# A gated-convolution and RG-LRU layer on eight cores: four sums of squares in four column quarters, their inverse roots spread through DRAM, and the gates of units 0 to 8 as 64 by 64 products

## The chip, the cores and the metric

The kernel runs on one Trainium2 chip, on 8 cores, each of which computes one of the 8 sequences of the batch; the cores exchange nothing. The metric is device microseconds of the slowest core. Before the change: 967.96 us, the median of 3 runs (967.92 to 968.32). TensorE multiplies matrices, DVE (VectorE) and ScalarE work element by element, POOL (GpSimd) does small jobs and issues the weight loads, and SP issues most of the other DMAs.

## The reference

```python
def reference(x, ln_g, w_in, conv_w, lru_conv_w, lru_conv_b, w_a, b_a, w_i, b_i,
              lam, conv_out_g, lru_out_g, w_out, final_g):
    xn = rms_norm(x, ln_g)
    proj = jnp.einsum('bsd,de->bse', xn, w_in)
    b_gate, c_gate, x_conv, g_conv, x_lru, g_lru = jnp.split(proj, splits, axis=-1)
    y_conv = b_gate * causal_depthwise_conv(c_gate * x_conv, conv_w)          # width 3
    y_conv = headwise_rms_norm(y_conv, 8, conv_out_g) * jax.nn.silu(g_conv)   # heads of 128
    u = causal_depthwise_conv(x_lru, lru_conv_w) + lru_conv_b                 # width 4
    r = sigmoid(u @ w_a per head + b_a);  i = sigmoid(u @ w_i per head + b_i) # heads of 64
    log_a = 8.0 * r * log_sigmoid(lam)
    h_t = exp(log_a_t) * h_{t-1} + sqrt(-expm1(2 * log_a_t)) * (i_t * u_t)
    y_lru = headwise_rms_norm(h, 16, lru_out_g) * jax.nn.silu(g_lru)          # heads of 64
    return rms_norm(x + jnp.concatenate([y_conv, y_lru], -1) @ w_out, final_g)
```

The width is 1024, a sequence has 4096 positions, and each of the six parts of proj has 1024 columns (8 blocks of 128). The code above is cut and in part put in words. rms_norm divides by the root of the mean square (plus 1e-6).

## The kernel before

A sequence is worked off in 4 stretches m of 1024 positions, and each stretch in 8 blocks j of 128 channels. One pair (m, j) is a unit u = 8 m + j, 32 in all. Channels lie on the partitions, positions along the row. A unit has six projections of two halves each (512 positions), called X (input of the LRU), XC, GL, GC, CC and BB. Each half is 8 matmuls of 128 by 128 by 512 into one of the PSUM banks 0 to 3, in the order of `ORDER` (units 9 to 31), `ORDER1` (units 1 to 8) or `ORDER0`. A projection can begin only when the one four places earlier has been read from its bank: `proj` (L423) waits for that reader. So XC half 0 of unit u+1 waits for the first `mul_b` of unit u, which reads BB half 0.

From unit 9 on, each unit also makes one block of 128 output rows (`out_half`, L519, two halves of 16 matmuls); units 1 to 8 have the projections alone. Output blocks 23 to 31 are left for after unit 31. The banks 4 to 7 are shared in turn by output halves, norms and gates (`aux`, L199).

What the other engines do in a unit, in their written order:

- ScalarE copies X (`copy_x`, `tap_x`), squares h of the unit before (`sq_h`, L744), makes the inverse roots of the norms by Ln and Exp (`ln_c`, `exp_c`, `ln_l`, `exp_l`, L749 to L769), copies XC, makes SiLU of GL and GC, the tanhs of the gates (`tanh_r`, `tanh_i`), the square of an x row and of an output row (`square_row`, L636), then Exp, Ln, Exp, Exp for the decay (`mult`, `decay`) and the square of y (`sq_y`).
- DVE: `add_out` of the output halves, `gate_c`, three `tap_u` (the width-4 convolution), `gate_l` (h times SiLU), `cast_u` (u to bf16 into `lUH`, what the gate products read), `final_c` and `final_l` of the unit before (SiLU-gated value, times gain, times inverse root, into Y), `mk_xn` (a normalised row block), `iu` (needs the last tanh), two `mul_c`, three `tap_c`, `final_out`, two `mul_b`, `drive`, `scan`. In units 1 to 8 `gate_l`, `mk_xn` and `final_l` stand between the two `mul_c`.
- The sums of squares over a head are products on TensorE: `norm_conv` (L500) multiplies the square of y by a 128 by 128 block of ones, so that each of the 128 partitions gets the head's sum, and `norm_lru` (L505) the square of h by a matrix with two 64 by 64 blocks of ones. With two halves each that is four matmuls of 512 columns. All four results stand spread over all partitions.
- The gates (`gate`, L479) take block-diagonal weights, two heads of 64 in a block. Units 0 to 8 take them as full 128 by 128 products with zeros off the diagonal, four a unit. From unit 9 (`by_block`) each is a pair of 64 by 64 products; half 1 is read from partitions exchanged in pairs (`gwx`, and two more casts in `cast_u`), so that four products lie on the four quadrants of the array.
- SP's queue is one written order for each unit: `transpose_x` (a DMA transpose of a row block), `load_x`, `store_out`, `load_r`. POOL's: small copies, two powers, `cast_w` (the weights of the unit after next, 1.5 MB) when BB is done, in units 0 to 7 `load_wout`.

## Time and profile before

| | |
|---|---|
| median of 3 runs | 967.96 us |
| the profiled execution: span of the slowest core (the other cores 965.2 and more) | 968.1 us |
| TensorE busy | 947.6 us, 98% |
| TensorE weight loads (beside the matmuls) | 427.4 us, 44% |
| DVE busy | 773.1 us, 80% |
| ScalarE busy | 761.7 us, 79% |
| POOL busy | 146.0 us, 15% |
| granted TensorE clock over the span, by core | 0.997 to 0.999 |

The profile comes from one execution on the slowest core. Busy shares are means over stages with different limits; the timeline of one engine in one unit shows which wait ends last. A matmul of 512 columns is listed with 379 ns, but the next one starts 216 ns after it, since they are pipelined.

### The profile page before, as it was taken

To read this page: it belongs to the slowest core of one execution; us is meant where nothing else is said; L and a number is where in the kernel's file an instruction comes from. 1 tells how busy PE (TensorE), PEld (TensorE's weight loads), DVE (VectorE), ACT (ScalarE), POOL (GpSimd) and SP (SyncE) were. 2 spreads that over 40 slices of the span, in tenths; PEclk is the share of its full clock that TensorE was granted. 3 is DMA by queue.
4 is the path that set the end of the run, shared out by engine and by line. 5 is a ranking of instruction groups with operands and counts; after the bars stand their busy time and mean duration, and the time that the engine had idled before them with its cause. 6 is when DMAs were issued, how large, how long until landed. Compare 5 with 4: busy or idle time off the path is not lost.

```text
span 968.1 us, 16378 instructions; the slowest of 8 cores (965.2 to 968.1 us)
## 1 busy us (share of the span) xinstructions
PE 947.6 (98%) x4560; PEld 427.4 (44%) x4560; DVE 773.1 (80%) x825; ACT 761.7 (79%) x1053; POOL 146.0 (15%) x274
## 2 busy tenths in 40 slices
PE   5999999999999999999999999999999999999997
PEld 3444444444444444444444444444444444444443
DVE  4699999998888878888878888878877877877644
ACT  5699999998877778877778877778777778777522
POOL 1222222221111111121111111111000011000000
PEclk9999999999999999999999999999999999999999
DMA  8787676777445565445565445554234453330342
GB/s 264 157 153 146 126 134 134 132 151 150 94 108 115 109 142 132 100 108 119 111 142 124 102 112 115 115 120 97 72 84 88 109 109 83 73 86 22 110 174 109
DMA packets 47464, 114.48 MB, mean 118 GB/s; under 512 B 28177, under 2 KB 28305, under 8 KB 43538
## 3 DMA queue, kind: packets, MB, share of 16 engines
q0 software_dynamic: 6624, 53.48, 32.8%
q1 hardware_dynamic: 40322, 59.59, 19.8%
q8 instruction: 41, 0.67, 0.3%
q14 instruction: 45, 0.37, 0.1%
q10 hardware_dynamic: 432, 0.37, 0.1%
HBM read 143.83 MB, written 16.78 MB: 166 GB/s over the span
## 4 chain that ended last, share of the span: by engine, by line
PE 95%; DMA 1%; ACT 1%; issue 1%; DVE 0%; SPq 0%; POOL 0%; ACTq 0%; DVEq 0%; POOLq 0%
PE ps L447 67%; PE ps L539 23%; PE ps L508 1%; PE ps L503 1%; DMA Y<-x 1%; PE ps L494 1%; PE ps L497 1%; ACT junk L652 0%; SPq L249 0%; PE ps L460 0%; POOL sti L344 0%; DVE cB L943 0%; ACT l L736 0%; ACT sti L658 0%; DVE cB L949 0%
## 5 line engine op out<-in xcount | busy, mean ns | idle before, releaser
L447 PE MATMUL ps<-xnT,wbuf 128*128 128x512 bf16 x3056 | 677.9, 379 | 0.9 <-ACT l L683 0.5
L447 PEld LDWEIGHTS ps<-xnT,wbuf 128*128 128x128 bf16 x3056 | 296.9, 98 | 365.8 <-issue 12.7
L539 PE MATMUL ps<-wout,Y 128*128 128x512 bf16 x1024 | 229.0, 379 | 0.0
L539 PEld LDWEIGHTS ps<-wout,Y 128*128 128x128 bf16 x1024 | 100.2, 98 | 120.8
L908 DVE SCALAR_TENSOR_TENSOR l<-l,PAR,l 128x1024 f32<-128x1024 f32 x96 | 123.0, 1281 | 10.2 <-ACT l L683 3.7
L1040 DVE TENSOR_TENSOR xr<-ps,xr 128x512 f32<-128x512 f32 x56 | 38.5, 690 | 89.0 <-PE ps L539 89.0
L764 ACT ACTIVATE l<-ps,epsb 128x512 f32<-128x512 f32 x64 | 42.1, 696 | 73.0 <-PE ps L508 73.0
L349 POOL TENSOR_TENSOR sto<-sto,mhalf 128x1 f32<-128x1 f32 x31 | 30.5, 985 | 375.3 <-DVE sto L1012 375.3
L943 DVE SCALAR_TENSOR_TENSOR cB<-cA,PAR,cB 128x1024 f32<-128x1024 f32 x64 | 82.1, 1282 | 6.3 <-POOL cA L371 3.0
L994 DVE TENSOR_TENSOR_SCAN l<-l,HS 128x1024 f32<-128x1024 f32 x32 | 75.2, 2351 | 7.2 <-DVE l L986 7.2
L754 ACT ACTIVATE cA<-ps,epsb 128x512 f32<-128x512 f32 x64 | 40.5, 687 | 31.5 <-PE ps L503 31.5
L703 ACT ACTIVATE cSG<-ps 128x512 f32<-128x512 f32 x64 | 38.2, 596 | 28.5 <-PE ps L447 28.3
L980 DVE SCALAR_TENSOR_TENSOR l<-l,l 128x1024 f32<-128x1024 f32 x32 | 39.1, 1223 | 24.3 <-ACT l L718 24.3
L652 ACT ACTIVATE junk<-xin 128x1024 bf16<-128x1024 f32 x28 | 30.6, 1094 | 22.9 <-DVE xin L1040 22.9
L710 ACT ACTIVATE l<-ps,PAR 128x512 f32<-128x512 f32 x64 | 45.1, 706 | 2.0 <-PE ps L497 2.0
L683 ACT ACTIVATE l<-ps,PAR 128x512 f32<-128x512 f32 x64 | 46.3, 776 | 0.0
L344 POOL TENSOR_TENSOR sti<-sti,mhalf 128x1 f32<-128x1 f32 x24 | 28.7, 1198 | 115.1 <-DVE sti L1006 115.1
L986 DVE TENSOR_TENSOR l<-l 128x1024 f32<-128x1024 f32 x32 | 39.1, 1221 | 6.1 <-ACT l L730 5.0
L949 DVE TENSOR_TENSOR cB<-ps,cB 128x512 f32<-128x512 f32 x64 | 41.2, 685 | 3.2
L697 ACT ACT_TABLE_LOAD x32 | 41.1, 1283 | 3.4 <-PE ps L447 2.9
L929 DVE TENSOR_TENSOR cA<-ps,cB 128x512 f32<-128x512 f32 x64 | 41.7, 682 | 1.0 <-PE ps L447 0.9
L967 DVE SCALAR_TENSOR_TENSOR Y<-cSG,PAR,cA 128x1024 bf16<-128x1024 f32 x32 | 41.0, 1282 | 0.7
(95 smaller groups left out, 1044.8 us busy)
## 6 DMA issues: line engine op xcount, KB each, us to landing
wbuf<-w_in_r POOLq DMA_DIRECT2D x30, 1536.0 KB, 14.0
xin<-x SPq DMA_DIRECT2D x28, 512.0 KB, 4.2
xr<-x SPq DMA_DIRECT2D x28, 512.0 KB, 13.1
out<-xr SPq DMA_DIRECT2D x27, 512.0 KB, 3.0
Y<-x SPq DMA_DIRECT2D x8, 512.0 KB, 11.6
wout<-w_out_r POOLq DMA_DIRECT2D x8, 512.0 KB, 15.0
l<-w_in_r SPq DMA_DIRECT2D x4, 512.0 KB, 14.0
out<-xin SPq DMA_DIRECT2D x4, 512.0 KB, 2.7
```

Of the source, the lines that this page charges most:

```text
L447: last = h.matmul(b, lhsT=wbuf[s][:, kk, k, :], rhs=xnT[m % 2][:, k, half(i)], start=(k == 0), stop=(k == NK - 1))
L539: last = h.matmul(bank[b], lhsT=y_block(m, t, c), rhs=wout[:, c, half(i)], start=(c == 0), stop=(c == 15))
L683: h.activation(out=l2[u % 2][:, half(i)], in_=pbank(u, "X", i), func=AF.Identity, scale=PW(j, P_LW + 3), bias=PW(j, P_LB)).then_inc(a_U, 1)
L697: h.activation(out=l5[u % 2][:, half(i)], in_=pbank(u, "GL", i), func=AF.Silu).then_inc(a_SL, 1)
L710: h.activation(out=l3[:, half(i)], in_=bank[abank("R", n)], func=AF.Tanh, scale=0.5, bias=PW(u % 8, P_BAH)).then_inc(a_TR, 1)
L764: h.activation(out=l4[:, half(i)], in_=bank[abank("NL", n)], func=AF.Ln, scale=1.0 / 64, bias=epsb[:]).then_inc(a_LL, 1)
L908: h.scalar_tensor_tensor(out=b[:], in0=l1[:, 3 - k:TS + 3 - k], scalar=PW(j, P_LW + 3 - k), in1=b[:], op0=ALU.mult, op1=ALU.add).then_inc( ...
L929: h.tensor_tensor(out=cA[:, 2 + i * H:2 + (i + 1) * H], in0=pbank(u, "CC", i), in1=cB[:, half(i)], op=ALU.mult).then_inc(v_CX, 1)
L943: h.scalar_tensor_tensor(out=cB[:], in0=cA[:, 2 - k:TS + 2 - k], scalar=PW(j, P_CW + 2 - k), in1=cB[:], op0=ALU.mult, op1=ALU.add).then_in ...
L949: h.tensor_tensor(out=cB[:, half(i)], in0=pbank(u, "BB", i), in1=cB[:, half(i)], op=ALU.mult).then_inc(v_Y, 1)
L967: h.scalar_tensor_tensor(out=y_of(m, 0, j), in0=tiles8(cSG[u % 2][:]), scalar=PW(j, P_CG), in1=tiles8(cA[:, 0:TS]), op0=ALU.mult, op1=ALU. ...
L994: h.tensor_tensor_scan(out=l2[u % 2][:], data0=l3[:], data1=l4[:], initial=HS[:, j:j + 1], op0=ALU.mult, op1=ALU.add).then_inc(v_H, 1)
```

## The change

The four norm products become one group, `norms`. Each gives 32 columns of the array (a quarter), reads one half of the square of y or of h, and writes 32 partitions of one bank. Partitions 0 to 63 then hold the convolution head's sum for the two halves, each 32 times over, and 64 to 127 the sums of the two LRU heads, each 16 times over (with the weight 2, so that one scale of 1/128 serves all). ScalarE makes the inverse roots of all four with one Ln and one Exp of 512 columns (`rstd_norms`) into `R4`. SP writes `R4` to a DRAM tensor and reads its rows back, each onto as many partitions as need it: two rows into `RC` for `final_c`, and the rest in two DMAs into the unit's `l2` for `final_l` (`spread_norms`, first in each of SP's units). `final_c` and `final_l` move behind `iu`; `gate_l` of units 1 to 8 moves to where `final_c` was. The gates of units 0 to 8 are made as those of the later ones, so that `cast_u` has three casts there too. `xn` has one buffer in place of two (with `lUH` for the odd ones of the first eight), the squares' unused output goes to `cY2`, and the waits follow.

```diff
+    rstd_d = dr("rstd", [128, H], F32, kind="Internal")
...
@@ -201,11 +199,9 @@
         if out_of(u) is not None:
             aux.append(("O", 2 * out_of(u)))
         if 1 <= u <= NU:
-            aux += [("NC", 2 * u - 2), ("NC", 2 * u - 1)]
+            aux.append(("N", u - 1))
         if out_of(u) is not None:
             aux.append(("O", 2 * out_of(u) + 1))
-        if 1 <= u <= NU:
-            aux += [("NL", 2 * u - 2), ("NL", 2 * u - 1)]
         if u < NU:
             aux += [("R", 2 * u), ("R", 2 * u + 1), ("I", 2 * u), ("I", 2 * u + 1)]
...
+    def spread_norms(h, u):
+
+        if not 0 <= u < NU:
+            return
+        l2u = l2[u % 2]
+        row = lambda r: bass.AP(rstd_d.tensor, r * H, [[0, 128 if r == 0 else 64], [32 * H, 2], [1, H]])
+        halves = lambda ap: ap.rearrange("p (a t) -> p a t", t=H)
+        h.wait_ge(a_RN, u + 1)
+        if u >= 1:
+            h.wait_ge(d_RC, 16 * u)
+            h.wait_ge(d_RL, 32 * u)
+        h.dma_start(out=rstd_d, in_=R4[:]).then_inc(d_N, 16)
+        h.wait_ge(d_N, 16 * (u + 1))
+        if u >= 1:
+            h.wait_ge(v_NC, u)
+        h.dma_start(out=halves(RC[:]), in_=row(0)).then_inc(d_RC, 16)
+        h.wait_ge(v_HM, u + 1)
+        h.wait_ge(p_HS, u + 1)
+        h.wait_ge(a_H2, u + 1)
+        for two in range(2):
+            h.dma_start(out=halves(l2u[two * 64:(two + 1) * 64, :]), in_=row(64 + 16 * two)).then_inc(d_RL, 16)
...
+            spread_norms(h, u - 1)
             transpose_x(h, u + 8)
             load_x(h, u + 10)
             if u == 2:
...
     def halo_a(h, u):
         m, j = divmod(u, 8)
         if u >= 1:
-            h.wait_ge(v_NC, u)
+            h.wait_ge(v_CV, 3 * u)
...
     def gate(h, u, gi, i):
 
         kind = "RI"[gi]
         b = aux_free(h, kind, 2 * u + i)
-        if u == 0:
-            h.wait_ge(v_gw, 2)
         h.wait_ge(v_U, 4 * u + 4)
-        if by_block(u):
-            if i == 1:
-                h.wait_ge(v_gw, 4)
-                h.wait_ge(v_UX, 2 * (u - 8))
-            last = None
-            for two in range(2):
-                chans, rows = slice(two * 64, (two + 1) * 64), slice((two ^ i) * 64, (two ^ i) * 64 + 64)
-                w = gw[rows, gi, u % 8, chans] if i == 0 else gwx[rows, gi, u % 8, :]
-                last = h.matmul(bank[b][chans, :], lhsT=w, rhs=lUH[rows, half(i)], start=True, stop=True)
-            last.then_inc((e_R, e_I)[gi], 1)
-            return
-        h.matmul(bank[b], lhsT=gw[:, gi, u % 8, :], rhs=lUH[:, half(i)], start=True, stop=True).then_inc(
-            (e_R, e_I)[gi], 1)
-
-    def norm_conv(h, u, i):
-        b = aux_free(h, "NC", 2 * u + i)
+        if i == 0 and u == 0:
+            h.wait_ge(d_gw, 16)
+        if i == 1:
+            if u == 0:
+                h.wait_ge(v_gw, 2)
+            h.wait_ge(v_UX, 2 * (u + 1))
+        last = None
+        for two in range(2):
+            chans, rows = slice(two * 64, (two + 1) * 64), slice((two ^ i) * 64, (two ^ i) * 64 + 64)
+            w = (gw, gwx)[i][rows, gi, u % 8, :]
+            last = h.matmul(bank[b][chans, :], lhsT=w, rhs=lUH[rows, half(i)], start=True, stop=True)
+        last.then_inc((e_R, e_I)[gi], 1)
+
+    def norms(h, u):
+
+        b = aux_free(h, "N", u)
         h.wait_ge(a_Y2, u + 1)
-        h.matmul(bank[b], lhsT=ones[:], rhs=cY2[:, half(i)], start=True, stop=True).then_inc(e_NC, 1)
-
-    def norm_lru(h, u, i):
-        b = aux_free(h, "NL", 2 * u + i)
         h.wait_ge(a_H2, u + 1)
-        h.matmul(bank[b], lhsT=blk[:], rhs=lUH[:, half(i)], start=True, stop=True).then_inc(e_NL, 1)
+        last = None
+        for j in range(4):
+            last = h.matmul(bank[b][j * 32:(j + 1) * 32, :], lhsT=nrm[:, j // 2, :],
+                            rhs=(cY2, lUH)[j // 2][:, half(j % 2)], start=True, stop=True)
+        last.then_inc(e_N, 1)
 
...
+                proj(h, u, 4)
                 if u == 1:
-                    h.wait_ge(d_nrm, 32)
-                norm_conv(h, u - 1, 0)
-                norm_conv(h, u - 1, 1)
-                proj(h, u, 4)
-                norm_lru(h, u - 1, 0)
-                norm_lru(h, u - 1, 1)
+                    h.wait_ge(d_nrm, 16)
+                norms(h, u - 1)
                 proj(h, u, 5)
                 proj(h, u, 6)
                 proj(h, u, 7)
                 gate(h, u, 0, 0)
                 gate(h, u, 0, 1)
                 gate(h, u, 1, 0)
+                gate(h, u, 1, 1)
                 proj(h, u, 8)
-                gate(h, u, 1, 1)
...
-            if 1 <= u <= NU:
-                norm_conv(h, u - 1, 0)
-                norm_conv(h, u - 1, 1)
             if 1 <= u < NU:
                 proj(h, u, 3)
+            if 1 <= u <= NU:
+                norms(h, u - 1)
             if out_of(u) is not None and out_of(u) not in (NG - 8, NG - 7):
                 out_half(h, out_of(u), 1)
-            if 1 <= u <= NU:
-                norm_lru(h, u - 1, 0)
-                norm_lru(h, u - 1, 1)
...
         if u >= 2 and i == 0:
-            h.wait_ge(a_H2, u - 1)
-            h.wait_ge(v_HM, u - 1)
-            h.wait_ge(p_HS, u - 1)
+            h.wait_ge(v_NL, u - 1)
...
     def sq_y(h, u):
         h.wait_ge(v_Y, 2 * u + 2)
         if u >= 1:
-            h.wait_ge(e_NC, 2 * u)
+            h.wait_ge(e_N, u)
+        h.wait_ge(a_SQ, sq_before(u))
         h.activation(out=cY2[:], in_=cB[:], func=AF.Square).then_inc(a_Y2, 1)
...
+    def rstd_norms(h, u):
+
+        h.wait_ge(e_N, u + 1)
+        if u >= 1:
+            h.wait_ge(d_N, 16 * u)
+        h.activation(out=R4[:], in_=bank[abank("N", u)], func=AF.Ln, scale=1.0 / 128, bias=epsb[:]).then_inc(a_LN, 1)
+        h.wait_ge(a_LN, u + 1)
+        h.activation(out=R4[:], in_=R4[:], func=AF.Exp, scale=-0.5).then_inc(a_RN, 1)
...
                 sq_h(h, u - 1)
-                ln_c(h, u - 1, 0)
-                ln_c(h, u - 1, 1)
                 copy_xc(h, u, 0)
-                exp_c(h, u - 1)
-                ln_l(h, u - 1, 0)
                 copy_xc(h, u, 1)
-                ln_l(h, u - 1, 1)
+                rstd_norms(h, u - 1)
                 square_row(h, "in", u + 9)
-                exp_l(h, u - 1)
                 silu_l(h, u, 0)
...
             if 1 <= u <= NU:
                 sq_h(h, u - 1)
-                ln_c(h, u - 1, 0)
-                ln_c(h, u - 1, 1)
-                exp_c(h, u - 1)
-                ln_l(h, u - 1, 0)
-                ln_l(h, u - 1, 1)
             if 1 <= u < NU:
                 copy_xc(h, u, 0)
             if 1 <= u <= NU:
-                exp_l(h, u - 1)
+                rstd_norms(h, u - 1)
...
     def cast_u(h, u):
         h.wait_ge(v_U, 4 * u + 3)
         if u >= 1:
-            h.wait_ge(e_NL, 2 * u)
-        if not by_block(u):
-            h.tensor_copy(out=lUH[:], in_=l2[u % 2][:]).then_inc(v_U, 1)
-            return
+            h.wait_ge(e_N, u)
         h.tensor_copy(out=lUH[:, half(0)], in_=l2[u % 2][:, half(0)]).then_inc(v_U, 1)
         for two in range(2):
...
     def final_c(h, u):
         m, j = divmod(u, 8)
-        h.wait_ge(a_RC, u + 1)
+        h.wait_ge(d_RC, 16 * (u + 1))
         h.wait_ge(v_YM, u + 1)
         y_free(h, u)
         h.scalar_tensor_tensor(out=y_of(m, 0, j), in0=tiles8(cSG[u % 2][:]), scalar=PW(j, P_CG),
-                               in1=tiles8(cA[:, 0:TS]), op0=ALU.mult, op1=ALU.mult).then_inc(v_NC, 1)
+                               in1=tiles8(RC[:]), op0=ALU.mult, op1=ALU.mult).then_inc(v_NC, 1)
 
     def final_l(h, u):
         m, j = divmod(u, 8)
-        h.wait_ge(a_RL, u + 1)
+        h.wait_ge(d_RL, 32 * (u + 1))
         h.wait_ge(v_HM, u + 1)
         y_free(h, u)
         h.scalar_tensor_tensor(out=y_of(m, 1, j), in0=tiles8(l5[u % 2][:]), scalar=PW(j, P_LG),
-                               in1=tiles8(l4[:]), op0=ALU.mult, op1=ALU.mult).then_inc(v_NL, 1)
+                               in1=tiles8(l2[u % 2][:]), op0=ALU.mult, op1=ALU.mult).then_inc(v_NL, 1)
...
                 tap_u(h, u, 3)
-                final_c(h, u - 1)
+                gate_l(h, u - 1)
                 cast_u(h, u)
                 mul_c(h, u, 0)
-                gate_l(h, u - 1)
                 stat_in(h, u + 9)
                 mk_xn(h, u + 8)
-                final_l(h, u - 1)
                 mul_c(h, u, 1)
                 tap_c(h, u, 0)
                 tap_c(h, u, 1)
                 iu(h, u)
+                final_c(h, u - 1)
                 tap_c(h, u, 2)
+                final_l(h, u - 1)
                 mul_b(h, u, 0)
                 mul_b(h, u, 1)
...
-            if 1 <= u <= NU:
-                final_c(h, u - 1)
-                final_l(h, u - 1)
...
                 tap_c(h, u, 0)
             if out_of(u) is not None and out_of(u) != LAST:
                 final_out(h, out_of(u))
+            if 1 <= u <= NU:
+                final_c(h, u - 1)
             if u < NU:
                 tap_c(h, u, 1)
                 tap_c(h, u, 2)
+            if 1 <= u <= NU:
+                final_l(h, u - 1)
+            if u < NU:
                 mul_b(h, u, 0)
                 mul_b(h, u, 1)
...
+    nrm = np.ones((128, 2, 32), f32)
+    nrm[:, 1] = 2.0
+    nrm[:64, 1, 16:] = 0.0
+    nrm[64:, 1, :16] = 0.0
```

## Rows read from the trace of the kernel before

**Rows 1.** the page's busy shares: us, share of the span, instructions

```profile
PE 947.6 (98%) x4560; PEld 427.4 (44%) x4560; DVE 773.1 (80%) x825; ACT 761.7 (79%) x1053; POOL 146.0 (15%) x274
```

**Rows 2.** the list of waits: total us, times, longest us

```profile
PE ps L447 <- ACT l L683: 0.5, 1, 0.5
```

**Rows 3.** timeline of TensorE, units 18 to 19: start, us, instruction, count

```profile
505.74 5.34 PE L447 MATMUL ps<-xnT,wbuf 128*128 128x512 bf16 x24
...
511.01 0.40 PE L494 MATMUL ps<-lUH,gw 64*64 64x512 bf16 x2
...
511.25 0.38 PE L494 MATMUL ps<-lUH,gw 64*64 64x512 bf16 x2
...
511.57 13.99 PE L447 MATMUL ps<-xnT,wbuf 128*128 128x512 bf16 x64
...
525.40 3.62 PE L539 MATMUL ps<-wout,Y 128*128 128x512 bf16 x16
```

**Rows 4.** timeline of DVE in unit 18; brackets: idle before, releaser

```profile
508.52 0.42 DVE L918 CAST lUH<-l 128x512 bf16<-128x512 f32 x1
...
509.88 1.28 DVE L967 SCALAR_TENSOR_TENSOR Y<-cSG,PAR,cA 128x1024 bf16<-128x1024 f32 x1
...
511.08 1.28 DVE L975 SCALAR_TENSOR_TENSOR Y<-l,PAR,l 128x1024 bf16<-128x1024 f32 x1
...
514.25 1.23 DVE L980 SCALAR_TENSOR_TENSOR l<-l,l 128x1024 f32<-128x1024 f32 x1 [0.64 <-ACT l L718]
...
518.95 2.67 DVE L943 SCALAR_TENSOR_TENSOR cB<-cA,PAR,cB 128x1024 f32<-128x1024 f32 x2 [0.22 <-POOL cA L371]
...
521.72 1.29 DVE L949 TENSOR_TENSOR cB<-ps,cB 128x512 f32<-128x512 f32 x2
```

**Rows 5.** timeline of ScalarE in unit 18

```profile
511.81 0.69 ACT L710 ACTIVATE l<-ps,PAR 128x512 f32<-128x512 f32 x1
...
512.86 1.29 ACT L718 ACTIVATE l<-ps,PAR 128x512 f32<-128x512 f32 x2
```

**Rows 6.** timeline of TensorE at the start of units 1 and 9

```profile
51.77 3.61 PE L447 MATMUL ps<-xnT,wbuf 128*128 128x512 bf16 x16 [0.36 <-DVE cB L949]
...
233.88 3.62 PE L539 MATMUL ps<-wout,Y 128*128 128x512 bf16 x16
```

**Rows 7.** timeline of DVE in units 3 and 4

```profile
119.45 1.22 DVE L986 TENSOR_TENSOR l<-l 128x1024 f32<-128x1024 f32 x1 [0.52 <-ACT l L730]
...
130.37 0.68 DVE L929 TENSOR_TENSOR cA<-ps,cB 128x512 f32<-128x512 f32 x1
...
132.17 1.27 DVE L1027 SCALAR_TENSOR_TENSOR xn<-xin,sti,lng 128x1024 bf16<-128x1024 f32 x1
...
141.72 1.23 DVE L986 TENSOR_TENSOR l<-l 128x1024 f32<-128x1024 f32 x1 [0.52 <-ACT l L730]
```

**Rows 8.** timeline of DVE and ScalarE in unit 31 and behind it

```profile
893.23 1.23 DVE L980 SCALAR_TENSOR_TENSOR l<-l,l 128x1024 f32<-128x1024 f32 x1 [1.83 <-ACT l L718]
...
900.40 1.29 DVE L949 TENSOR_TENSOR cB<-ps,cB 128x512 f32<-128x512 f32 x2
...
905.78 1.06 ACT L747 ACTIVATE lUH<-l 128x1024 bf16<-128x1024 f32 x1 [2.06 <-DVE l L994]
```

**Rows 9.** groups (weight load of a gate product) and timeline near the start

```profile
L494 PEld LDWEIGHTS ps<-lUH,gw 64*64 64x64 bf16 x92 | 3.2, 104 | 9.7 <-issue 9.7
...
12.74 1.28 DVE L1027 SCALAR_TENSOR_TENSOR xn<-Y,sti,lng 128x1024 bf16<-128x1024 f32 x1 [0.69 <-ACT sti L661]
...
14.17 1.01 PE L515 MATMUL ps<-idb,xn 128*128 128x128 bf16 x8 [2.20 <-DVE xn L1027]
```

**Rows 10.** DMA issues of the page: count, KB each, median us to landing

```profile
wbuf<-w_in_r POOLq DMA_DIRECT2D x30, 1536.0 KB, 14.0
...
xin<-x SPq DMA_DIRECT2D x28, 512.0 KB, 4.2
...
xr<-x SPq DMA_DIRECT2D x28, 512.0 KB, 13.1
```

More of the change, by code:

```diff
@@ L74, in build_program @@
     xr = [sb("xr%d" % i, [128, D], F32) for i in range(2)]
-    xn = [sb("xn%d" % i, [128, D], BF16) for i in range(2)]
-    junk = sb("junk", [128, D], BF16)
+    xn = sb("xn", [128, D], BF16)
     st_i = [sb("sti%d" % i, [128, 4], F32) for i in range(8)]
@@ L226, in build_program, with sq_before @@
     sq_at = {use: n for n, use in enumerate(squares)}
+    def sq_before(u):
+        way, g = ("in", u + 9) if u + 9 < NG else ("out", u - 9)
+        return sq_at[(way, g)] + 1
     PW = lambda j, k: PAR[:, j, k:k + 1]
@@ L240, in build_program, with xn_of @@
     tiles8 = lambda ap: ap.rearrange("p (a t) -> p a t", t=128)
+    def xn_of(g):
+        return lUH if g < 8 and g % 2 else xn
     def load_x(h, g):
@@ L298, in sp_program @@
             load_w(h, kind)
-        h.dma_start(out=ones[:], in_=ones_d).then_inc(d_nrm, 16)
-        h.dma_start(out=blk[:], in_=blk_d).then_inc(d_nrm, 16)
+        h.dma_start(out=nrm[:].rearrange("p a c -> p (a c)"), in_=nrm_d).then_inc(d_nrm, 16)
         load_x(h, 8)
@@ L514, in transposes @@
         for k in range(NK):
[L515 removed]
+            last = h.transpose(out=bank_bf[b][:, k * 128:(k + 1) * 128], in_=xn_of(g)[:, k * 128:(k + 1) * 128],
                                identity=idb[:])
@@ L639, in square_row @@
             h.wait_ge(a_SQ, n)
+        if way == "out":
+            h.wait_ge(e_N, min(g + 9, NU))
+        elif g >= 10:
+            h.wait_ge(e_N, g - 9)
         if way == "in":
@@ L1236, in host_inputs @@
         "ident_bf": np.eye(128, dtype=f32).astype(ml_dtypes.bfloat16),
-        "ones_bf": np.ones((128, 128), f32).astype(ml_dtypes.bfloat16),
-        "blk_bf": blk.astype(ml_dtypes.bfloat16),
+        "norm_bf": nrm.reshape(128, 64).astype(ml_dtypes.bfloat16),
     }
```

90 lines of the change are left out of this document (27 added, 63 removed).

## The prediction

> **What bounds the kernel now.** I read the page's busy shares first: TensorE is busy 98% of the span [rows 1]. The list of waits says the same from the other side: past the start, its longest wait for another engine is 0.5 us in all [rows 2]. So today every microsecond taken from TensorE's stream would count, if the other engines can follow. Whether they can isn't in the shares but in the timeline of one unit, so I read one steady unit (of units 9 to 31), engine by engine [rows 3 to 5], then units 1 to 8 [rows 6, 7], and the end [rows 8].
>
> A steady unit lasts 29.15 us (output products of unit 9 at 233.88 and of unit 19 at 525.40 [rows 3, 6]). The reader should see three things. TensorE has no gap. DVE stands 0.64 us ahead of iu, waiting for the last tanh of ScalarE, and from iu to mul_b it has only a gap of 0.22 [rows 4]. And the product that frees a bank for TensorE, the first mul_b (521.72 to 522.41), ends 1.26 us before TensorE begins the projection that needs this bank (XC0 of the next unit, 1.73 ahead of 525.40, so 523.67). That 1.26 us is all the slack of this ring.
>
> **What TensorE saves.** A 512-column matmul costs 0.216 us (64 in 13.83, from 511.57 to 525.40 [rows 3]). The four products of ones and blk cost 4 x 0.216 = 0.86 us a unit. In their place stand four products on a quarter of the columns each. Bounds: side by side at no extra, 0.22; one behind the other with a switch before them, 0.94. Nearest are the gate products, which share the array by quadrants: their second group of four begins at 511.25 and the next projection at 511.57, 0.32 us, and the switch ahead of the first costs 511.01 - 505.74 - 24 x 0.216 = 0.08. I take 0.40. TensorE's own unit is then 29.15 - 0.86 + 0.40 = 28.69 us. The gate change takes 0.86 - 0.56 = 0.30 us from each of units 0 to 8.
>
> **What ScalarE and DVE do.** ScalarE drops four Ln and two Exp for one Ln and one Exp of half a row; it waits before and after. In the steady units DVE keeps its work, but final_c and final_l (1.20 us each: 509.88 to 511.08, and the next alike [rows 4]) move from ahead of iu to behind it: final_c behind final_out, final_l between the last tap_c and mul_b. This decides the case. Ahead of iu they filled time in which DVE has to wait for the tanhs anyway; behind it they lie on the way to mul_b.
>
> **The steady ring after the change**, counted from the start of the gates, G (511.01 [rows 3]). The first pair ends at G + 0.40, and a consumer starts 0.10 after its producer's end (514.15 to 514.25), so tanh_r begins at G + 0.50; before, ScalarE was late and began it at G + 0.80. From there to iu 2.44 (511.81 to 514.25 [rows 4, 5]). From iu to mul_b it was 7.47; the wait of 0.22 for POOL's halo copy goes, since final_c covers it; final_c adds 1.20; final_l adds 1.20, less 0.18 because mul_b no longer follows the tap it depends on (that step is 1.28 + 0.10 now, 1.20 then): 7.47 - 0.22 + 1.20 + 1.02 = 9.47. The first half of mul_b 0.69. From DVE to TensorE 0.15 (12.74 + 1.28 = 14.02, and 14.17 [rows 9]). So XC0 can begin at G + 13.25. TensorE is there at 523.67 - 511.01 = G + 12.66 and waits 0.59 us in every unit. From XC0 to the next G, by TensorE's own pace: XC0 1.73, output half 3.45, GL0 1.73, norms 0.40, output half 3.45, three projections and the switch 5.27, together 16.03. The unit: 13.25 + 16.03 = 29.28 us, against 29.15. In units 24 to 31, without mk_xn and stat_in, iu to mul_b is 7.17 now (893.23 to 900.40 [rows 8]; no halo wait in it), so 9.39, and the unit 29.20. TensorE's whole gain is eaten: 15 x 0.13 + 7 x 0.05 = +2.3 us.
>
> **Units 1 to 8.** TensorE's unit is 104 x 0.216 = 22.47 us and DVE's 22.27 (drive at 119.45 and at 141.72 [rows 7]), so DVE has nearly nothing to give. After: the 0.52 us for which drive waits for ScalarE go; the cast of u, one of 0.61, becomes three of 1.36 together (508.52 to 509.88 [rows 4]), +0.75; the dependent start ahead of mul_b, -0.18: 22.32 us of plain DVE work. On top comes a new wait. TensorE now needs 96 x 0.216 + 0.08 + 0.56 + 0.40 = 21.8 us, so it stands ahead of the gates until the last cast. From this cast: 0.15 to TensorE, gates 0.56, CC1 1.73, and 0.27 back to DVE (a matmul ends 0.38 after its start, 0.16 behind the next one's start, and 0.10 as above): 2.71 us until the second mul_c can start. DVE has the first mul_c, stat_in and mk_xn for this time, 0.60 + 0.07 + 1.20 = 1.87 us (each row's duration less the overlap of 0.07 [rows 7]). It waits 0.84. Unit: 23.16 us. From XC0 of unit 1 (51.77) to that of unit 9 (233.88 - 1.73 = 232.15) it is 180.4 us now [rows 6] and 8 x 23.16 = 185.3 after: +4.9.
>
> **The way through DRAM.** Per unit a store of 256 KB, then loads of together 1 MB on SP's queue, the first half of them for final_c. The nearest rows are loads of 512 KB: 4.2 us in a mostly clear stretch, 13.1 beside a weight load [rows 10]. The store has half those bytes: 2.1 to 6.5. In steady units R4 is ready about 1.3 us before the second output half ends, when the weight load is nearly through; the copy for final_c lands some 7 us later, and final_c reads it about 14 us later (iu at 8.2 behind the output half, then 4.4): hidden. Behind SP's waits stand transpose_x, load_x, store_out and load_r; they wait for mk_xn and final_out, which DVE reaches later still, so nothing is held up. In units 1 to 8, counted from the start of drive: R4 is ready at about 7.2 (drive and scan 3.7, sq_h, norms, two copies, Ln, Exp), final_c's turn is at 18.3 (iu ends 2.71 + 4.0 behind the last cast, which ends at 11.6). That leaves 11.1 us. Clear, the trip is 2.1 + 4.2 = 6.3 us; wholly beside weight loads 6.5 + 13.1 = 19.6. The weight load takes 14.0 [rows 10] and is issued with BB, some 5 us ahead of drive, so the store lies beside it and the load mostly behind it: I take 10, hidden with next to nothing to spare.
>
> **The end.** After unit 31 the norms stand ahead of the second output half instead of behind it. TensorE is there at G + 0.56 + 5 x 1.73 + 30 x 0.216 = G + 15.7. sq_h ends at 2.94 (iu) + 9.39 + 5.38 (mul_b 900.40 to sq_h 905.78) + 1.06 = G + 18.8, with 0.15 more 18.9 [rows 8]. It waits 3.2 us; 3.45 us of products covered this before. Saved around it 2 x 0.46. Together +2.3. The trip behind it (6.3 us, some 3 for the other half of the loads, 1.3 for Ln and Exp, 1.2 for final_l) fits in the 12.5 us of products that follow.
>
> **Sum.** 968.1 + 4.9 + 2.3 + 2.3 = 977.6 us, against the profiled execution's own 968.1. The median of the runs (967.96) is 0.1 below it, so the forecast is 977.5. With the ring 0.3 us either way in 22 units, and the new wait of units 1 to 8 between 0.6 and 1.0, the likeliest case runs from 970 to 986.
>
> **Rivals.**
> A. TensorE stays the bound: the tanhs come early enough and DVE follows. For it: 98% busy and no waits [rows 1, 2]. Against: the ring above. Steady units of 28.69 give -0.46 x 22 = -10.1; units 1 to 8 at DVE's plain 22.32 give 178.6 for 180.4, -1.8; the end +2.3: 958.5. Chance 0.20, of which 0.13 by over 0.2% faster and 0.07 part of the way, about 968.
> B. The four norm products don't run side by side: 0.94 for 0.40, on the ring in 22 units, +11.9: 989. For it: the quarters are in no row; against: the quadrants do run side by side [rows 3]. Chance 0.10.
> C. The trip through DRAM comes late in units 1 to 8 and DVE stands at final_c, with the casts, taps and mul_b of the unit behind it. It decides once the trip exceeds 11.1 us; 1 to 2 us a unit, +8 to +16: 986 to 994. For it: 13.1 us beside a weight load [rows 10]; against: this load is through before the longer part. Chance 0.15.
> The forecast as told, slower: 0.55.
>
> The page "TensorEngine Tiling (Array Packing)" of the Trainium skill (Restrictions, and Key Properties) speaks for B: column tiling switches the fast weight load off, and a change of the tiling mode drains the array. The weight load of a gate product is 104 ns [rows 9]; four of that length bare ahead of the norms would make their group 0.82 us, an estimate by that row, and the time 987. The page "DMA: Bandwidth & Descriptors" of the Trainium skill (Queues, rings and completion order) speaks for C: each engine takes turns between its queues packet by packet, so that by it the short rows of these copies would each wait for a large packet of a weight load. The 13.1 against 4.2 us agrees.
>
> A measurement of this kernel tells about 0.2%, 2 us, from no change. Faster 0.13; same 0.08 (0.07 of A and 0.01 from the low edge of the forecast); slower, the rest, 0.79. The range from 965 to 988 leaves out most of A below and the upper ends of B and C.
>
> **What would show it.** TensorE waiting about 0.6 us for mul_b in each unit from 9 on; units of 29.3 and 23.2 us; DVE idle some 2.4 us ahead of iu; in units 1 to 8 DVE waiting for CC1 and TensorE for the cast; a norm group of 0.4 us; about 3 us of waiting for sq_h after unit 31; no wait at final_c or final_l. Steady units below 29.0, or DVE standing at a final, would make the forecast wrong.

## The result, and the profile after

The changed kernel takes 1103.52 us, the median of 5 runs (1078.37 to 1133.87), against 967.92 us for the kernel before (5 runs, 967.66 to 968.32). In some executions the cores of one die ran at a lower clock than the others or the time lay over 1.5% above the kernel's fastest, and everything compared from here on goes by the rest: for the changed kernel two runs, 1078.37 and 1089.22, 1083.8 in the middle. The ratio is 1.119, with a 95% interval from 1.114 to 1.125. The forecast was 977.5 us and its range ended at 988: the sign was right, the size was not. The profiled execution has a span of 1077.3 us on its slowest core; the traces below explain its 109 us.

The page of the kernel after, its lines of the span, the busy shares [rows 1], the granted clock in 40 slices, the packets, and the DMA issues (count, KB each, median us from issue to landing) [rows 10]:

```profile
span 1077.3 us, 16392 instructions; the slowest of 8 cores (1039.1 to 1077.3 us)
PE 985.8 (92%) x4596; PEld 422.1 (39%) x4596; DVE 777.2 (72%) x841; ACT 681.1 (63%) x925; POOL 144.1 (13%) x273
PEclk9998887788899999899999999998999999999999
DMA packets 69850, 156.39 MB, mean 145 GB/s; under 512 B 30081, under 2 KB 30209, under 8 KB 65922
...
wbuf<-w_in_r POOLq DMA_DIRECT2D x30, 1536.0 KB, 15.8
RC<-rstd SPq DMA_DIRECT2D x32, 512.0 KB, 8.6
l<-rstd SPq DMA_DIRECT2D x64, 256.0 KB, 10.5
xin<-x SPq DMA_DIRECT2D x28, 512.0 KB, 11.9
xr<-x SPq DMA_DIRECT2D x28, 512.0 KB, 9.1
...
rstd<-R SPq DMA_DIRECT2D x32, 256.0 KB, 3.7
```

DVE is busy for as long as before (777.2 against 773.1 us), so the work is the same, and TensorE's share has fallen from 98 to 92%. The new rows are the store (3.7 us) and the loads of the inverse roots: 8.6 us for the half that final_c reads, which I had put between 4.2 and 13.1, and 10.5 us for each of the two loads of final_l's half. And rows that the change doesn't touch have moved: xin, the plain 512 KB load of the same queue, lands after 11.9 us instead of 4.2. Not all did: xr, which was slow before, went from 13.1 to 9.1, and the weight load only from 14.0 to 15.8 [rows 10].

What that does is in the list of waits of the kernel after (total us, times, longest us); before, TensorE's longest for another engine past the start was 0.5 in all [rows 2]:

```profile
DVE Y L964 <- DMA l<-rstd: 35.3, 18, 4.1
DVE Y L956 <- DMA RC<-rstd: 30.1, 15, 5.5
...
PE ps L471 <- DVE cB L938: 56.8, 28, 8.1
PE ps L471 <- DMA xnT<-xn: 8.4, 2, 5.2
```

DVE stands at final_c (L956) and final_l (L964), and TensorE at the projection behind mul_b (L938). The chain of waits from 180 us shows one such case whole (start, us, what):

```profile
180.45 15.04 DMA l<-rstd
...
196.85 0.69 DVE cB L938
...
197.68 8.62 PE ps L471 x24
...
234.89 5.45 DMA rstd<-R
...
242.43 13.35 DMA xnT<-xn
```

The load for final_l takes 15 us, mul_b comes behind final_l, TensorE behind mul_b. Later in the same chain it is the store and a DMA transpose (13.35 us; the 24 of the kernel have a median of 12.0) that come last: other DMAs are slow too, not the new ones alone. And this transpose started late as well. DVE had made its input at 238.75, but it stands behind spread_norms in SP's written order, and SP waited there for the landing of the store and issued the three loads first:

```profile
237.47 1.28 DVE L1016 SCALAR_TENSOR_TENSOR xn<-xin,sti,lng 128x1024 bf16<-128x1024 f32 x1
...
242.43 2.48 SPq L266 DMA_TRANSPOSE xnT<-xn  x1
```

The windows of the kernel after, with the granted clock and DMA share behind the five engines:

```profile
60.00:300.00 240.00, 211.22 (x864) 83.58 (x863) 170.37 (x176) 155.63 (x205) 36.73 (x63) 0.82 0.91 147
...
90.00:165.00 75.00, 71.36 (x291) 27.98 (x290) 56.95 (x62) 52.24 (x68) 12.94 (x21) 0.81 0.87 146
197.70:203.30 5.60, 5.60 (x14) 2.03 (x15) 5.16 (x5) 4.78 (x7) 1.25 (x3) 0.50 0.99 211
```

and of the kernel before:

```profile
60.00:300.00 240.00, 240.00 (x1123) 108.27 (x1122) 215.05 (x214) 223.78 (x304) 50.80 (x79) 1.00 0.69 134
```

The DMA engines are busier (0.91 for 0.69) while they move hardly more (147 for 134 GB/s). The clock shows two things that must be kept apart. Behind the standstill of TensorE (5.36 us idle before 197.68) the granted clock is 0.50, the lower level of 1.2 GHz, until 203.3, though TensorE works without a gap there: the 24 products from 197.68 take 8.62 us in the chain, 5.2 at the spacing of 0.216. So such a wait is paid for again behind it. The other is a stretch at 0.81, neither 1.2 nor 2.4 GHz, from 90 to 251 us: 72 products take 19.01 us in it, 16.01 at full clock in the first experiment. It isn't the work of any one wait, and it isn't what makes the loss: cores 6 and 7 of this execution have no such stretch (core 6 has 1.00 from 141 to 214) and take 1067.9 and 1076.8 us all the same. On core 2 it costs at most some 28 us, an estimate from 0.19 of its 150 busy us.

By stage, from one scan of DVE to the next, on this slowest core: units 1 to 8 take 239.5 us together, 178.8 before (+61); the 23 intervals behind take 713.7, before 23 x 29.15 = 670.5 (+43). The worst single ones are 35.5 and 34.9 us. Yet six of them are 29.27 or 29.28, and these hold what the forecast was about. On the other seven cores the 23 take 685 to 706 us, and 7 to 14 of them are such.

### The profile page after: what moved, and what is told of

Read it like the earlier page. It is cut to its first block, busy times and chain, and to the rows that moved or that the text cites. A ratio compares the mean times of both kernels' runs of the same rounds, so it can differ in the third digit from the quotient of the medians.

```text
span 1077.3 us, 16392 instructions; the slowest of 8 cores (1039.1 to 1077.3 us)
## 1 busy us (share of the span) xinstructions
PE 985.8 (92%) x4596; PEld 422.1 (39%) x4596; DVE 777.2 (72%) x841; ACT 681.1 (63%) x925; POOL 144.1 (13%) x273
## 2 busy tenths in 40 slices
DMA packets 69850, 156.39 MB, mean 145 GB/s; under 512 B 30081, under 2 KB 30209, under 8 KB 65922
## 4 chain that ended last, share of the span: by engine, by line
PE 44%; DMA 31%; ACT 9%; issue 7%; DVE 5%; SPq 2%; DVEq 0%; ACTq 0%; POOL 0%; POOLq 0%
PE ps L471 27%; PE ps L561 16%; DMA l<-rstd 16%; DMA rstd<-R 5%; DMA out<-xr 5%; DMA xnT<-xn 2%; DVE cB L938 2%; ACT L741 1%; ACT l L741 1%; ACT l L745 1%; ACT l L743 1%; DMA Y<-x 1%; SPq L307 1%; DMA RC<-rstd 1%; ACT R L770 1%
## 5 line engine op out<-in xcount | busy, mean ns | idle before, releaser
L471 PE MATMUL ps<-xnT,wbuf 128*128 128x512 bf16 x3056 | 723.3, 397 | 66.3 <-DVE cB L938 56.8
L471 PEld LDWEIGHTS ps<-xnT,wbuf 128*128 128x128 bf16 x3056 | 303.0, 101 | 470.2 <-issue 194.1
L561 PE MATMUL ps<-wout,Y 128*128 128x512 bf16 x1024 | 233.8, 385 | 4.2 <-DVE Y L964 4.2
L758 ACT ACTIVATE cY<-cB 128x1024 bf16<-128x1024 f32 x32 | 33.8, 1056 | 90.9 <-DVE cB L938 90.9
L706 ACT ACTIVATE cB<-ps 128x512 f32<-128x512 f32 x64 | 38.1, 605 | 63.8 <-DVE cSG L944 60.9
L964 DVE SCALAR_TENSOR_TENSOR Y<-l,PAR 128x1024 bf16<-128x1024 f32 x32 | 41.0, 1282 | 35.5 <-DMA l<-rstd 35.3
L956 DVE SCALAR_TENSOR_TENSOR Y<-cSG,PAR,RC 128x1024 bf16<-128x1024 f32 x32 | 41.0, 1282 | 30.1 <-DMA RC<-rstd 30.1
L918 DVE TENSOR_TENSOR cA<-ps,cB 128x512 f32<-128x512 f32 x64 | 42.0, 686 | 25.2 <-PE ps L471 24.8
L407 POOL COPY HS<-l 128x1 f32<-128x1 f32 x32 | 12.6, 394 | 279.3 <-DVE l L983 279.3
L669 ACT ACTIVATE cY<-xr 128x1024 bf16<-128x1024 f32 x27 | 28.5, 1057 | 32.9 <-DVE xr L1029 32.9
L669 ACT ACTIVATE cY<-xin 128x1024 bf16<-128x1024 f32 x28 | 29.9, 1066 | 28.6 <-DVE xin L1029 28.6
## 6 DMA issues: line engine op xcount, KB each, us to landing
wbuf<-w_in_r POOLq DMA_DIRECT2D x30, 1536.0 KB, 15.8
l<-rstd SPq DMA_DIRECT2D x64, 256.0 KB, 10.5
xin<-x SPq DMA_DIRECT2D x28, 512.0 KB, 11.9
```

The costliest lines, as they stand in the source:

```text
L471: last = h.matmul(b, lhsT=wbuf[s][:, kk, k, :], rhs=xnT[m % 2][:, k, half(i)], start=(k == 0), stop=(k == NK - 1))
L561: last = h.matmul(bank[b], lhsT=y_block(m, t, c), rhs=wout[:, c, half(i)], start=(c == 0), stop=(c == 15))
L669: h.activation(out=cY2[:], in_=buf, func=AF.Square, accum_out=acc[:, 0:1]).then_inc(a_SQ, 1)
L918: h.tensor_tensor(out=cA[:, 2 + i * H:2 + (i + 1) * H], in0=pbank(u, "CC", i), in1=cB[:, half(i)], op=ALU.mult).then_inc(v_CX, 1)
L956: h.scalar_tensor_tensor(out=y_of(m, 0, j), in0=tiles8(cSG[u % 2][:]), scalar=PW(j, P_CG), in1=tiles8(RC[:]), op0=ALU.mult, op1=ALU.mult). ...
L964: h.scalar_tensor_tensor(out=y_of(m, 1, j), in0=tiles8(l5[u % 2][:]), scalar=PW(j, P_LG), in1=tiles8(l2[u % 2][:]), op0=ALU.mult, op1=ALU. ...
```

## The experiments

Each ran in three rounds against the kernel before, whose median was between 968.80 and 969.23 us. Diffs are against the kernel after.

**Without the trip.** final_c multiplies by ones and final_l by h; Ln and Exp are made, and nothing is stored or loaded. It asks whether the forecast without its DMAs was right.

```diff
-            spread_norms(h, u - 1)
...
-        h.wait_ge(d_RC, 16 * (u + 1))
+        h.wait_ge(a_RN, u + 1)
...
-        h.wait_ge(d_RL, 32 * (u + 1))
+        h.wait_ge(a_RN, u + 1)
```

> The changed kernel without the store of R4 and without the loads behind it: final_c multiplies by ones and final_l by h, so the inverse roots reach nothing; every other step and its place stay, and final_c and final_l wait for ScalarE's Exp alone. Theory Q (the ring of the prediction is right, all that lies above it comes from the copies through DRAM): units of 29.3 us from unit 9 on and 23.2 us before, granted clock near 1, time 977 us (972 to 982). Rival P (the rest is TensorE's own: column quarters, or the clock falling because of the short waits of the ring): 1040 us or more, clock still near 0.95.

Measured: 984.01 us, ratio 1.016 (1.014 to 1.017), a little above what was expected; granted clock 0.995 to 0.999. So the trip costs 1083.8 - 984.0 = 99.8 us, and the rest of the change 15.2. Of the difference in the profiled executions (1077.3 and 981.8) 40 us are the same products taking longer at a lower clock (TensorE busy 985.8 us for 945.9), the rest is waiting. Timeline of TensorE of this kernel (start, us, instruction, count, idle before and releaser), a unit of the first eight, a steady one and the end:

```profile
180.09 0.40 PE L518 MATMUL ps<-lUH,gw 64*64 64x512 bf16 x2
180.99 0.40 PE L518 MATMUL ps<-lUH,gwx 64*64 64x512 bf16 x2 [0.50 <-DVE lUH L910]
181.22 0.41 PE L518 MATMUL ps<-lUH,gw 64*64 64x512 bf16 x2
181.56 0.40 PE L518 MATMUL ps<-lUH,gwx 64*64 64x512 bf16 x2
181.90 16.01 PE L471 MATMUL ps<-xnT,wbuf 128*128 128x512 bf16 x72
...
502.81 1.89 PE L471 MATMUL ps<-xnT,wbuf 128*128 128x512 bf16 x8 [0.39 <-DVE cB L937]
...
918.12 0.61 PE L528 MATMUL ps<-cY,nrm 128*32 128x512 bf16 x2 [2.89 <-ACT lUH L764]
```

and of DVE, the same unit of the first eight:

```profile
179.97 0.87 DVE L910 CAST lUH<-l 64x512 bf16<-64x512 f32 x2
...
183.98 0.69 DVE L917 TENSOR_TENSOR cA<-ps,cB 128x512 f32<-128x512 f32 x1 [1.15 <-PE ps L471]
```

The steady units last 29.27 us and TensorE waits for mul_b in each, as forecast. The units of the first eight last 23.48, not 23.16: the second mul_c (183.98) waits 1.15 us, not 0.84. The first gate pair starts at 180.09 on the first cast, the exchanged pair must wait for the last cast until 180.99, and behind it the rest of the four no longer starts together (0.23, 0.34 and 0.34 us from one pair to the next and to CC1). From that pair to CC1 at 181.90 it is 0.91 us, where I had counted 0.56 for the whole group.

**Half the loads.** The store and the load for final_c stay, the two for final_l go (it multiplies by what l2 holds). It asks whether the cost goes with the bytes.

```diff
-        for two in range(2):
-            h.dma_start(out=halves(l2u[two * 64:(two + 1) * 64, :]), in_=row(64 + 16 * two)).then_inc(d_RL, 16)
```

> The changed kernel without the two loads into l2: final_l multiplies by h and not by the inverse root. The store and the load for final_c stay: 384 of 640 short packets a unit. Theory Q, in the form that the load of packets counts: the excess over 977 us falls to a third or less, 985 to 1015 us. Rival L (what counts is the length of the trip store, wait, load for final_c, with its waits on SP): the trip stays and so does most of the excess, 1040 us or more.

Measured: 1006.1 us (1004.79 to 1011.48), ratio 1.040 (1.037 to 1.043). Half the loaded bytes cost 22.1 us over the kernel without the trip, all of them 99.8, more than four times as much. This doesn't single out the bytes: with the two loads four of the six rows read are gone too, and with them the distances of 32 KB. All of it falls on units 1 to 8; the 23 intervals behind take 673 to 676 us on every core, as without the trip.

**Six rows side by side, 4 KB packets.** The same inverse roots on the same partitions, but only the six rows that are read are stored, both halves of a row behind one another, so that each partition reads one piece of 4 KB.

```diff
-    rstd_d = dr("rstd", [128, H], F32, kind="Internal")
+    rstd_d = dr("rstd", [3, TS], F32, kind="Internal")
...
+        for k, r in enumerate((0, 64, 80)):
+            for a in range(2):
+                h.dma_start(out=rstd_d[k:k + 1, half(a)], in_=R4[r + 32 * a:r + 32 * a + 1, :]).then_inc(d_N, 16)
```

> The changed kernel with the same values, but only the six rows of R4 that are read again are stored (six stores of 2 KB, the two halves of each sum side by side), and each partition is loaded by one packet of 4 KB: 262 packets a unit for 640, 12 KB stored for 256 KB, the same 1 MB loaded, from as few DRAM rows as before. Theory Q (number of packets): 985 to 1010 us. Rival H (128 partitions read the same few DRAM rows, and these are hot): the loads take as long as before, 1060 us or more.

Measured: 990.76 us, ratio 1.023 (1.021 to 1.024). 93.0 us of the 99.8 are gone while the loads still bring 1 MB a unit. Three things changed together: packets, store, and places. The next runs take them apart.

**Own rows.** The kernel after with its store, and loads of the same shape and packets, but each partition reads rows of x that are its own.

```diff
-        row = lambda r: bass.AP(rstd_d.tensor, r * H, [[0, 128 if r == 0 else 64], [32 * H, 2], [1, H]])
+        row = lambda r: bass.AP(x_d.tensor, r * D, [[D, 128 if r == 0 else 64], [128 * D, 2], [1, H]])
```

> The changed kernel, its store as it is, but the loads take for each partition rows of its own from x instead of the shared rows of the inverse roots, so the values multiplied are not the inverse roots; packets, their size and their number are the same. Theory Q (number of packets): as the changed kernel, 1060 to 1110 us. Rival H (hot rows): the loads come near the 4 us of other 512 KB loads, 980 to 1010 us.

Measured: 993.6 us (992.69 to 1002.34), ratio 1.029 (1.024 to 1.033), with the 69,850 packets and 156.39 MB of the kernel after to the last one. So neither their number nor their size, nor the store, makes the loss by itself.

**Six rows adjacent, 2 KB packets.** The six rows stored as in the third run, but each half row is a piece of its own again; all six lie in 12 KB.

```diff
+        row = lambda k: bass.AP(rstd_d.tensor, k * H, [[0, 128 if k == 0 else 64], [3 * H, 2], [1, H]])
```

> As e3_compact (six rows stored, side by side in 12 KB, right values), but loaded by packets of 2 KB again: 512 load packets a unit, as in the changed kernel, that share six rows. Theory S (what costs is that many short packets read the same rows): well above e3_compact's 991 us, 1040 us or more. Rival W (the 256 KB store is what hurts, by its traffic or by the rows being 32 and 64 KB apart): as e3_compact, 985 to 1000 us.

Measured: 995.78 us, ratio 1.027 (1.025 to 1.030). Rows that 128 partitions share are not slow by being shared.

**Shared rows of x, at the distances of the kernel after.** Full store; the loads read x in place of rstd, so nothing that was just written is read.

```diff
+        row = lambda r: bass.AP(x_d.tensor, r * H, [[0, 128 if r == 0 else 64], [32 * H, 2], [1, H]])
```

> As the changed kernel, store and packets as they are, but the shared rows that all partitions load are rows of x at the same distances, which nobody writes; the values multiplied are not the inverse roots. Theory S (shared rows): like the changed kernel, 1050 us or more, against 994 for rows of their own. Rival N (the rows are slow since they were written just before): near e4_own_rows, 985 to 1005 us.

Measured: 1106.2 us (1104.85 and 1107.56), ratio 1.142 (1.139 to 1.144): all of the loss, and a little more, without a load of fresh data.

**Shared rows of x, adjacent.** As the last, the six rows moved together.

```diff
+        row = lambda r: bass.AP(x_d.tensor, (0, 64, 80).index(r) * H, [[0, 128 if r == 0 else 64], [3 * H, 2], [1, H]])
```

> As e6_shared_x (full store of 256 KB, 512 load packets of 2 KB a unit, shared rows of x, wrong values), but the six shared rows lie side by side in 12 KB instead of 32 and 64 KB apart. Theory F (what costs is shared rows at distances of 32 and 64 KB): 985 to 1005 us, as e5_adjacent_2k. Rival W (the store of 256 KB together with shared rows): 1060 us or more, as e6_shared_x.

Measured: 998.09 us, ratio 1.032 (1.027 to 1.037). This and the run before differ in addresses alone. The DMA issues of the one with the rows 32 and 64 KB apart:

```profile
RC<-x SPq DMA_DIRECT2D x32, 512.0 KB, 9.0
l<-x SPq DMA_DIRECT2D x64, 256.0 KB, 11.4
xin<-x SPq DMA_DIRECT2D x28, 512.0 KB, 11.5
```

and of the one with them in 12 KB:

```profile
RC<-x SPq DMA_DIRECT2D x32, 512.0 KB, 5.3
l<-x SPq DMA_DIRECT2D x64, 256.0 KB, 5.4
xin<-x SPq DMA_DIRECT2D x28, 512.0 KB, 5.2
```

The loads fall from 9.0 and 11.4 to 5.3 and 5.4 us, and with them the untouched xin from 11.5 to 5.2. One core of eight, the slowest of the profiled execution of 1007 us, had a single interval of 45.5 us among the first eight even so (its xin load took 38 us).

**Six rows, far.** The mirror of the run with adjacent rows, on the kernel's own data: six rows stored, in the places of the kernel after.

```diff
-        h.dma_start(out=rstd_d, in_=R4[:]).then_inc(d_N, 16)
...
+        for r in (0, 32, 64, 80, 96, 112):
+            h.dma_start(out=rstd_d[r:r + 1, :], in_=R4[r:r + 1, :]).then_inc(d_N, 16)
```

> The changed kernel with right values, but only the six rows that are read again are stored (12 KB for 256 KB), at their old places 32 and 64 KB apart. Theory F (the distances): 1050 us or more, as the changed kernel. Rival W (the store): 985 to 1005 us.

Measured: 1095.9 us (1094.41 and 1097.46) against 968.88, about 1.13; there is no interval, and only the size is used. Against the 995.78 us of the adjacent rows it is 100 us more for the place of six rows.

**A padded pitch.** The kernel after with rows of 2304 B in place of 2048, so that the rows read are 36 and 72 KB apart.

```diff
-    rstd_d = dr("rstd", [128, H], F32, kind="Internal")
+    rstd_d = dr("rstd", [128, H + 64], F32, kind="Internal")
```

> The changed kernel with right values and the full store; only the pitch of the DRAM tensor is 2304 bytes for 2048, so that the shared rows are 36 and 72 KB apart. Theory F, if it is the round distance that counts: 985 to 1005 us. If any large distance does it, or the store: 1050 us or more.

Measured: 1057.05 us (1053.39 to 1068.52), ratio 1.093 (1.087 to 1.099). The round distance is a part of it, 27 us; most stays. The stages say more than the sum (us from scan to scan, the least and the most of the eight cores, one execution each):

| | units 1 to 8 | the 23 intervals behind |
|---|---|---|
| without the trip | 188.4 | 673 |
| six rows adjacent | 190 to 198 | 673 |
| padded pitch | 207 to 272 | 673 to 676 |
| the kernel after | 233 to 270 | 685 to 714 |
| shared rows of x, at its distances | 243 to 277 | 683 to 713 |

The padding took the whole loss out of the later units, where store and load for final_c now come to 2.1 + 6.3 us (medians from 320 to 900 us), and little out of the first eight, where they come to 8.3 + 8.8 (from 50 to 260). There a second way to lose time shows, which the slowest core of the kernel after doesn't have. From the waits and the chain of the slowest core of this run:

```profile
ACT cY L669 <- DMA xin<-x: 53.4, 4, 26.9
PE ps L471 <- ACT l L712: 43.2, 3, 24.0
...
74.39 45.31 DMA xin<-x
```

The plain load of an x row takes 45 us, ScalarE stands at its square, and TensorE behind ScalarE. In the kernel after, core 6 has the same (24.8 us of waiting for xin; that load took 43 us, the DMA transpose just before it 41, the next store of the inverse roots 26), and core 7 more weakly. Before the change, without the trip, with own rows and in the two kernels that store six rows side by side, no transfer past the first 30 us takes over 25. Why a few take this long isn't shown.

**The finals ahead of iu.** The kernel without the trip, with final_c and final_l of units from 9 on back where they stood: the test of the step that decided the forecast.

```diff
+            if 1 <= u <= NU:
+                final_c(h, u - 1)
+                final_l(h, u - 1)
...
-            if 1 <= u <= NU:
-                final_c(h, u - 1)
...
-            if 1 <= u <= NU:
-                final_l(h, u - 1)
```

> As e1_no_trip (no store, no loads, ones and h in place of the inverse roots), but in units 9 to 31 and behind them final_c and final_l stand ahead of iu again, where they were before the change. Theory R (the ring: the finals behind iu make TensorE wait for mul_b): units of 28.7 us instead of 29.27, no wait of TensorE, 981.8 - 22 x 0.58 and some 2 us less at the end: 968 to 971 us. Rival: the place of the finals doesn't matter and 29.27 is TensorE's own time with the column quarters: 984 as e1_no_trip.

Measured: 969.01 us against 969.23, ratio 1.000 (0.998 to 1.002), 15.0 us less than with the finals behind iu. The span goes from 981.8 to 967.1: a steady unit from 29.27 to 28.72 us, and with a first one of 27.53 the 23 intervals are 13.7 us shorter; and TensorE's wait after unit 31 goes from 2.89 to 1.15.

**A version from what was learned.** The quarters only for the units 8 to 30, whose inverse roots have time; units 0 to 7, 31 and the gates as before; R4, RC and the DRAM rows in bf16, the six rows adjacent, one piece of 2 KB per partition; final_c ahead of iu, final_l behind the last tap_c.

```diff
+    rstd_d = dr("rstd", [6, H], BF16, kind="Internal")
...
+    def quart(v):
+
+        return 8 <= v < NU - 1
...
+        for r, k, c in ((0, 0, 4), (80, 4, 2)):
+            h.dma_start(out=rstd_d[k:k + c, :], in_=R4[r:r + 32 * (c - 1) + 1:32, :]).then_inc(d_N, 16)
...
+                if quart(u - 1) and FINAL_C_FIRST:
+                    final_c(h, u - 1)
```

> A kernel for use: norms of units 8 to 30 in column quarters, units 0 to 7 and 31 and all gates as before the change. R4 in bf16, its six rows stored by two DMAs and loaded by one packet of 2 KB a partition, 512 KB a unit in all; final_c stands ahead of iu, behind mk_xn, final_l behind the last tap_c. By the ring TensorE is at G + 12.66 and mul_b ends at 12.05, so units 9 to 31 last 28.69 us: 968.8 - 23 x 0.46 = 958 us (956 to 962) with the trip hidden. Rival: the load for final_c lands after iu could begin (some 7 us behind the second output half), DVE waits there, and it is 966 us or more.

Measured: 959.86 us against 969.23, ratio 0.990 (0.989 to 0.992). It beats both kernels. Its timeline of TensorE, from one unit's gates to the next:

```profile
506.94 0.40 PE L558 MATMUL ps<-lUH,gw 64*64 64x512 bf16 x2
...
535.68 0.40 PE L558 MATMUL ps<-lUH,gw 64*64 64x512 bf16 x2
```

and of DVE:

```profile
509.94 1.23 DVE L1081 SCALAR_TENSOR_TENSOR l<-l,l 128x1024 f32<-128x1024 f32 x1 [1.17 <-ACT l L798]
```

The unit is 28.74 us, 0.41 less than before; 22 times that is 9.0 us, and the span is 9.2 shorter (958.9 for 968.1), near the 958 that was expected. Several things changed at once here, so no single one is tested by it. final_c now fills half of the time for which DVE has to wait at iu anyway.

## Why the prediction was wrong

**The way through DRAM: the step that failed.** The time that the trip may take was forecast well: from the end of the Exp to the turn of final_c the kernel without the trip has 11.3 us in the first eight units (176.67 to 187.97; 11.1 forecast) and 14.1 in the later ones (512.19 to 526.28; about 14). What failed is the time that it takes. The forecast took 10 us in the first eight and 7 in the later ones, by rows of loads in which each partition fetches its own data [rows 10], and called both hidden. The issues of the kernel after, medians from 50 to 240 us and from 300 to 900 us:

```profile
RC<-rstd SPq DMA_DIRECT2D x6, 512.0 KB, 8.4
l<-rstd SPq DMA_DIRECT2D x12, 256.0 KB, 10.4
...
rstd<-R SPq DMA_DIRECT2D x7, 256.0 KB, 4.8
...
RC<-rstd SPq DMA_DIRECT2D x20, 512.0 KB, 8.6
l<-rstd SPq DMA_DIRECT2D x40, 256.0 KB, 11.1
...
rstd<-R SPq DMA_DIRECT2D x20, 256.0 KB, 3.8
```

Store and load for final_c come to 13.2 us in the first eight, past the 11.3, and to 12.4 in the later ones, inside the 14.1 but near its end, so that every load somewhat longer is waited for. Two more terms stood at nothing. The half for final_l got no time of landing within the units. It has 13.7 us in the first eight and takes some 16.5, an estimate from the medians above (4.8 and 10.4) and 1.3 us from the store's landing to its issue, and DVE stood longest for it in all (35.3 us). And "nothing is held up" behind SP's waits was wrong: the transpose of 242.43 had been ready since 238.75, and TensorE then waited 5.22 us for it.

Why the loads are long the experiments show. A few rows of DRAM, 32 and 64 KB apart and read by 64 or 128 partitions each, are slow to read and slow other DMAs of the core; both the sharing and the distance are needed. The pair with addresses alone exchanged (1106.2 and 998.1), and the pair on the kernel's own data (1095.9 and 995.8), show the distance, own rows (993.6) the sharing; number and size of packets (own rows), fresh data (shared x) and the full store (shared x adjacent, 998.1) are excluded as the cause by themselves. By what mechanism the memory is slow so far apart isn't settled. Nor is where between 12 and 32 KB it begins, or whether it matters that eight cores do it at once: neither was tried.

**Rival C** named the place (DVE at a final, mul_b behind it) but only for units 1 to 8 and by the weight load. With the rows adjacent this is what is left: 990.8, 995.8 and 998.1 us, 7 to 14 above the kernel without the trip, their later units at 29.27. C had +8 to +16. In the kernel after, the same mechanism runs in the first eight units and in 9 to 17 of the 23 intervals behind, by core, and the half clock behind each long standstill adds to it.

**The steady ring: right.** Timeline of TensorE in the kernel after, in an undisturbed unit (compare [rows 3]):

```profile
517.04 0.39 PE L528 MATMUL ps<-cY,nrm 128*32 128x512 bf16 x2
517.04 0.39 PE L528 MATMUL ps<-lUH,nrm 128*32 128x512 bf16 x2
517.37 3.63 PE L561 MATMUL ps<-wout,Y 128*128 128x512 bf16 x16
...
526.11 0.40 PE L518 MATMUL ps<-lUH,gw 64*64 64x512 bf16 x2
...
526.67 12.26 PE L471 MATMUL ps<-xnT,wbuf 128*128 128x512 bf16 x56
539.31 1.89 PE L471 MATMUL ps<-xnT,wbuf 128*128 128x512 bf16 x8 [0.39 <-DVE cB L938]
...
555.38 0.40 PE L518 MATMUL ps<-lUH,gw 64*64 64x512 bf16 x2
```

and of DVE (compare [rows 4]):

```profile
529.11 1.23 DVE L969 SCALAR_TENSOR_TENSOR l<-l,l 128x1024 f32<-128x1024 f32 x1 [2.36 <-ACT l L733]
```

The unit is 555.38 - 526.11 = 29.27 us for a forecast of 29.28. XC0 begins at G + 13.20 (13.25). The wait reads 0.39 and not 0.59 because the trace counts it from the modelled end of the last matmul; by the spacing of starts, 526.67 + 56 x 0.216 = 538.77, it is 0.54. DVE stands 2.36 us ahead of iu (2.4). The units 24 to 31 were 29.27 instead of 29.20, 0.5 us together.

**The norm group: 0.33 us for 0.40**, so **rival B** falls: four quarters side by side, the switch included. The rule of the page "TensorEngine Tiling (Array Packing)" of the Trainium skill that I had weighed for it, a drain at the change of tiling, is too small here to be seen beside 0.33 us.

**Rival A** falls as well: with nothing of DRAM in it, the kernel is 984.0 us and not 958.5, and TensorE waits in every steady unit. That its bound was the place of the finals, and this step of the forecast sound, is shown by moving them alone: -15.0 us.

**Units 1 to 8: a term mis-sized.** DVE's plain work was 22.32 us as counted. The wait for CC1 was 1.15 for 0.84, since the gate group falls apart: 8 x 0.32 = 2.6 us more, of 3.6 in all (188.9 us from XC0 of unit 1 to that of unit 9, for 185.3).

**The end: right**, 2.89 us of waiting for sq_h for 3.2.

Without the trip the sum of the steps, 977.6, stands against a span of 981.8. So all but 4 us of what was missed is the way through DRAM.

## What to carry to other kernels

When a change adds a broadcast from DRAM, ask what the pattern of addresses does to all the other transfers, not only whether its own landing is hidden; lay the rows that many partitions read next to each other (here 100 us for the place of six rows). A price from the trace holds for the pattern of addresses it was measured on, and an unseen pattern needs a wide upper bound, since a late DMA in a ring stops every engine and the clock can fall to half behind it. Give every copy of a trip its own landing time and its own deadline, and count what stands behind it in the issuing queue. Work moved behind a wait of its engine is added to the ring, work kept ahead of it is free, up to the length of the wait.
